# Routed expert products: three passes over high and low parts in place of one float32 product

**Profiler page.** One profiled execution on the slowest core, in us unless ns is written; L12 is line 12 of the kernel. 1 busy time (PEld: TensorE's weight loads), 2 busy tenths in 40 slices (PEclk: granted clock), 3 DMA queues, 4 the chain that ended last, 5 costly groups with the idle time before them and its releaser, 6 DMA issues.

```text
span 3954.2 us, 45367 instructions
## 1 busy us (share of the span) xinstructions
PE 3569.1 (90%) x14248; PEld 2207.6 (56%) x14248; DVE 1170.8 (30%) x2319; ACT 755.9 (19%) x1339; POOL 507.1 (13%) x418
## 2 busy tenths in 40 slices
PE   7899999999988999999999499999998899999984
PEld 3478777897534444444444248777853444444442
DVE  2242341232412222222222345243332222222223
ACT  2342231211111111111111234232211111111111
POOL 0000300000011111211211200200001121112112
PEclk9989999999989999999989799899989999999997
DMA  6310103433259999999998410102326999999996
GB/s 225 97 33 27 62 22 105 135 118 140 93 204 314 299 312 303 319 313 317 320 297 283 156 44 6 56 17 82 105 99 231 309 310 301 305 304 321 314 303 194
DMA packets 221226, 771.06 MB, mean 195 GB/s; under 512 B 37330, under 2 KB 85620, under 8 KB 166980
## 3 DMA queue, kind: packets, MB, share of 16 engines
q1 hardware_dynamic: 174420, 596.12, 41.5%
q0 software_dynamic: 46704, 173.50, 17.5%
HBM read 671.68 MB, written 97.88 MB: 195 GB/s over the span
## 4 chain that ended last, share of the span: by engine, by line
PE 60%; DMA 28%; DVE 5%; issue 3%; ACT 1%; POOLq 1%; SPq 0%; DVEq 0%; POOL 0%; ACTq 0%
DMA acc<-region_q,idx 14%; DMA region_c<-h_rows,idx 13%; PE ps L783 9%; PE ps L719 6%; PE ps L690 6%; PE ps L697 5%; PE ps L698 5%; PE ps L699 5%; PE ps L890 5%; PE ps L909 4%; PE ps L747 4%; PE ps L983 3%; PE ps L1000 2%; PE ps L811 1%; DVE region_q L1430 1%
## 5 line engine op out<-in xcount | busy, mean ns | idle before, releaser
L719 PE MATMUL ps<-con,region_c 128*128 128x128 f32 x2342 | 392.0, 304 | 190.0 <-DMA region_c<-h_rows,idx 163.7
L719 PEld LDWEIGHTS ps<-con,region_c 128*128 128x128 f32 x2342 | 334.2, 179 | 400.7 <-DMA region_c<-h_rows,idx 218.6
L747 PE MATMUL ps<-region_k,region_q 128*128 128x512 f32 x1136 | 502.5, 595 | 1.8 <-DVE region_q L1389 1.8
L747 PE MATMUL ps<-region_v,region_q 128*128 128x512 f32 x1120 | 492.4, 592 | 0.8 <-DVE region_q L1389 0.8
L1050 ACT ACTIVATE region_q<-ps 128x512 f32<-128x512 f32 (+2 forms) x310 | 195.2, 630 | 902.6 <-PE ps L783 513.5
L747 PEld LDWEIGHTS ps<-region_k,region_q 128*128 128x128 f32 x1136 | 211.9, 192 | 241.7 <-issue 241.7
L747 PEld LDWEIGHTS ps<-region_v,region_q 128*128 128x128 f32 x1120 | 207.9, 191 | 235.4 <-issue 234.4
L1765 POOL DMA_INDIRECT region_c<-h_rows,idx x145 | 142.6, 984 | 1338.7 <-DVE idx L1384 1207.7
L783 PE MATMUL ps<-region_k,region_c 128*128 128x512 f32 x568 | 299.8, 677 | 1.0 <-DVE region_c L1401 1.0
L783 PE MATMUL ps<-region_v,region_c 128*128 128x512 f32 x560 | 286.7, 659 | 1.0 <-DVE region_c L1401 1.0
L699 PE MATMUL ps<-region_x_split,ring_split 128*128 128x384 f32 (+2 forms) x800 | 284.8, 356 | 0.0
(11 more groups left out here) (268 smaller groups left out, 4398.2 us busy)
## 6 DMA issues: line engine op xcount, KB each, us to landing
region_k<-in_w_exp_gate SPq DMA_DIRECT2D x71, 1024.0 KB
region_k<-in_w_exp_up SPq DMA_DIRECT2D x71, 1024.0 KB
region_k<-in_w_exp_down SPq DMA_DIRECT2D x71, 1024.0 KB, 8.0
region_v<-in_w_exp_gate SPq DMA_DIRECT2D x70, 1024.0 KB
region_v<-in_w_exp_up SPq DMA_DIRECT2D x70, 1024.0 KB
region_v<-in_w_exp_down SPq DMA_DIRECT2D x70, 1024.0 KB, 8.0
ring<-in_w_mod SPq DMA_DIRECT2D x24, 2048.0 KB, 8.0
ring<-in_w_in SPq DMA_DIRECT2D x26, 1024.0 KB, 5.5
```

The lines of the kernel that those rows point to most:

```text
L719: last = nc.tensor.transpose(ps[0:t.shape[1], at:at + t.shape[0]], t, ident[0:t.shape[0], 0:t.shape[0]])
L747: last = mm(m_gu[s], xgT[:, s, k, :], wgu[s][:, :, k, :], start=k == 0, stop=k == DK - 1)
```

**Timings so far.**

| what | us |
|---|---|
| median of 3 runs | 3968.25 (3947.91 to 4012.96) |
| the profiled execution (its own time is among the three above, not marked) | span 3954.2 |
| TensorE busy (PE) | 3569.1 (90%) |
| VectorE busy | 1170.8 (30%) |
| ScalarE busy | 755.9 (19%) |
| GpSimd busy | 507.1 (13%) |
| one float32 matmul of 512 columns, L747, mean from start to modelled end | 0.595 |

**Task.**

```python
def moe_ffn(h, w_router, router_bias, w_eg, w_eu, w_ed, w_sg, w_su, w_sd):   # h (T, 1024)
    ...          # sigmoid scores, group-limited top 8 of 64 experts, weights wts
    # rows sorted by expert, each expert padded to blocks of MOE_BLOCK = 128 rows
    def expert_block(args):
        tok, e = args
        xb = h_pad[tok]                                                # (128, 1024)
        return (jax.nn.silu(xb @ w_eg[e]) * (xb @ w_eu[e])) @ w_ed[e]  # 1024 -> 256 -> 1024
    y = lax.map(expert_block, (row_tok.reshape(n_blocks, MOE_BLOCK), block_e)).reshape(n_rows, D)
    routed = jnp.zeros((T + 1, D), h.dtype).at[row_tok].add(y * row_w[:, None])[:T]
    shared = (jax.nn.silu(h @ w_sg) * (h @ w_su)) @ w_sd
    return routed + shared
```

**Patch.** Every operand of the routed products is split into a high part (the value copied to fp32r) and a low part (the value less its high part), and each float32 product becomes three passes: high by high, low by high, high by low. The high parts of the weights are made by ScalarE in the space of the ring of panels (gu_hi, dn_hi), the low parts by VectorE (gate and up) and GpSimd (down) in the place of the loaded weights. The tokens and the hidden rows are split out of PSUM by ScalarE (high) and VectorE (low). ScalarE alone now moves the results out of PSUM. The diff, cut to its core (the views of the buffers, the semaphores' names and the prologues' first steps are partly left out):

```diff
         hTb = C[:, 3200:3712].rearrange("p (a n) -> p a n", a=2)
+        hT_hi = C_r[:, 3200:3712].rearrange("p (a n) -> p a n", a=2)
+        hT_lo = HT_r[:, 2048:2560].rearrange("p (a n) -> p a n", a=2)
         oh = C[:, 3712:4480].bitcast(BF16).rearrange("p (a t s) -> p a t s", a=2, t=NT)
-        xgT = Q[:, 0:2048].rearrange("p (a k s) -> p a k s", a=2, k=DK)
+        xT_hi, xT_lo = (v[:, 0:2048].rearrange("p (a k s) -> p a k s", a=2, k=DK) for v in (Q_r, HT_r))
         yb = Q[:, 2048:4096].rearrange("p (a n) -> p a n", a=2)
         WSL = [K, VY]
         wgu = [w[:, 0:4096].rearrange("p (g k n) -> p g k n", g=2, k=DK) for w in WSL]
         wdn = [w[:, 4096:6144].rearrange("p (c n) -> p c n", c=2) for w in WSL]
+        wgu_lo = [w[:, 0:4096].rearrange("p (g k n) -> p g k n", g=2, k=DK) for w in (K_r, VY_r)]
+        wdn_lo = [w[:, 4096:6144].rearrange("p (c n) -> p c n", c=2) for w in (K_r, VY_r)]
+
+        def gu_hi(l, s):
+
+            at = SLOT * ((panel_no["router", l] + s) % RING)
+            return ring_r[:, at:at + 4096].rearrange("p (g k n) -> p g k n", g=2, k=DK)
+
+        def dn_hi(l, s):
+
+            at = SLOT * (panel_no["shd", l] % RING) + 2048 * (1 - s)
+            return ring_r[:, at:at + 2048].rearrange("p (c n) -> p c n", c=2)
+
         comb = [w[:, 2048 * i:2048 * i + 2048].rearrange("p (a n) -> p a n", a=2) for w in WSL for i in range(3)]
...
-                def gate_up(s, turns, n):
-                    pe.wait_ge(sl[f"wgu{s}"], 32 * turns)
-                    pe.wait_ge(sl["xgT_a"], n + 1)
-                    pe.wait_ge(sl["xgT_b"], n + 1)
+                def gate_up(s, n):
+                    high, low = gu_hi(l, s), wgu_lo[s]
+                    pe.wait_ge(sl["x_low"], n + 1)
                     for k in range(DK):
-                        last = mm(m_gu[s], xgT[:, s, k, :], wgu[s][:, :, k, :], start=k == 0, stop=k == DK - 1)
+                        if k % 4 == 0:
+                            pe.wait_ge(sl["gu_low"], 2 * n + 1 + k // 4)
+                        mm(m_gu[s], xT_hi[:, s, k, :], high[:, :, k, :], start=k == 0, stop=False)
+                        mm(m_gu[s], xT_lo[:, s, k, :], high[:, :, k, :], start=False, stop=False)
+                        last = mm(m_gu[s], xT_hi[:, s, k, :], low[:, :, k, :], start=False, stop=k == DK - 1)
                     last.then_inc(sl["gu_done"], 1)
 
...
                             n, s = UNROLL * m + r + 1, (r + 1) % 2
                             half = UNROLL // 2 * m
                             with pe.If(n < n_blocks):
-                                gate_up(s, half + (r + 1) // 2 + 1, n)
+                                gate_up(s, n)
                                 turn_tokens(1 - s, 16 * (half + (r + 2) // 2 + 1))
                                 pe.wait_ge(sl["idx_ready"], n + 2)
                                 slots_of(r + 1, n + 3)
                             with pe.If(n <= n_blocks):
-                                pe.wait_ge(sl[f"wdn{1 - s}"], 16 * (half + r // 2 + 1))
-                                pe.wait_ge(sl["hT_ev"], n)
-                                pe.wait_ge(sl["y_a"], n)
-                                pe.wait_ge(sl["y_b"], n)
+                                pe.wait_ge(sl["dn_low"], n)
+                                pe.wait_ge(sl["hT_low"], n)
+                                pe.wait_ge(sl["y_out"], n)
+                                high, low = dn_hi(l, 1 - s), wdn_lo[1 - s]
                                 for side in range(2):
+                                    o, a, b = m_y[:, 512 * side:512 * side + 512], 512 * side, 512 * side + 512
                                     for cc in range(2):
-                                        last = mm(m_y[:, 512 * side:512 * side + 512], hTb[:, 1 - s, cc * P:cc * P + P],
-                                                  wdn[1 - s][:, cc, 512 * side:512 * side + 512], start=cc == 0, stop=cc == 1)
+                                        xh, xl = hT_hi[:, 1 - s, cc * P:cc * P + P], hT_lo[:, 1 - s, cc * P:cc * P + P]
+                                        mm(o, xh, high[:, cc, a:b], start=cc == 0, stop=False)
+                                        mm(o, xl, high[:, cc, a:b], start=False, stop=False)
+                                        last = mm(o, xh, low[:, cc, a:b], start=False, stop=cc == 1)
                                 last.then_inc(sl["dn_done"], 1)
...
-            def moe(l):
+            def moe(l, part):
                 sl = L[l]
-                act.wait_ge(tab_ready, l + 1)
-                n_blocks = act.value_load(tab[0:1, 2 * TABN:2 * TABN + 1], min_val=1, max_val=max_blocks(l))
-
-                def tokens(s, count):
+                if part == "turns":
+                    act.wait_ge(tab_ready, l + 1)
+                    n_blocks = act.value_load(tab[0:1, 2 * TABN:2 * TABN + 1], min_val=1, max_val=max_blocks(l))
+
+                def gate_up_high(s, n, turns):
+
+                    act.wait_ge(sl[f"wgu{s}"], 32 * turns)
+                    for k in (0, 4):
+                        copy(gu_hi(l, s)[:, :, k:k + 4, :], wgu[s][:, :, k:k + 4, :]).then_inc(sl["gu_high"], 1)
+
+                def down_high(s, n, turns):
+
+                    act.wait_ge(sl[f"wdn{s}"], 16 * turns)
+                    copy(dn_hi(l, s), wdn[s]).then_inc(sl["dn_high"], 1)
+
+                def tokens_high(s, count):
                     act.wait_ge(sl["tr_done"], count)
-                    copy(xgT[:, s, 0:4, :], m_tr[:, 0:512].rearrange("p (k s) -> p k s", k=4)).then_inc(sl["xgT_a"], 1)
+                    copy(xT_hi[:, s, :, :], m_tr.rearrange("p (k s) -> p k s", k=DK)).then_inc(sl["x_high"], 1)
 
                 def silu(s, count):
                     act.wait_ge(sl["gu_done"], count)
                     A_(s1[:, s, :], m_gu[s][:, 0:DE], ACT.Silu).then_inc(sl["silu_done"], 1)
 
-                act.sem_inc(sl["y_a"], 1)
-                tokens(0, 1)
+                def hidden_high(s, n):
+                    act.wait_ge(sl["hT_done"], n + 1)
+                    copy(hT_hi[:, s, :], m_h).then_inc(sl["hT_high"], 1)
+
+                if part == "first":
+                    gate_up_high(0, 0, 1)
+                    return
+                act.sem_inc(sl["y_out"], 1)
+                tokens_high(0, 1)
+                gate_up_high(1, 1, 1)
                 silu(0, 1)
-                tokens(1, 2)
+                tokens_high(1, 2)
+                down_high(0, 0, 1)
+                hidden_high(0, 0)
                 with act.Fori(0, max_turns(l) // UNROLL) as m:
                     with act.If(UNROLL * m < n_blocks):
                         for r in range(UNROLL):
                             n, s = UNROLL * m + r + 1, (r + 1) % 2
+                            half = UNROLL // 2 * m
+                            with act.If(n + 1 < n_blocks):
+                                gate_up_high(1 - s, n + 1, half + (r + 2) // 2 + 1)
                             with act.If(n < n_blocks):
                                 silu(s, n + 1)
-                                tokens(1 - s, n + 2)
+                                tokens_high(1 - s, n + 2)
+                                down_high(s, n, half + (r + 1) // 2 + 1)
                             with act.If(n <= n_blocks):
                                 act.wait_ge(sl["dn_done"], n)
-                                act.wait_ge(sl[f"scat{1 - s}"], 16 * (UNROLL // 2 * m + r // 2 + 1))
-                                copy(yb[:, 1 - s, 0:512], m_y[:, 0:512]).then_inc(sl["y_a"], 1)
+                                act.wait_ge(sl[f"scat{1 - s}"], 16 * (half + r // 2 + 1))
+                                copy(yb[:, 1 - s, :], m_y).then_inc(sl["y_out"], 1)
+                            with act.If(n < n_blocks):
+                                hidden_high(s, n)
...
+                    if n == len(active(l)) - 2:
+                        last.then_inc(drained["act"], 1)
+                        last = None
+                        moe(l, "first")
                 elif kind == "moe":
-                    moe(l)
+                    moe(l, "turns")
...
-                def tokens(s, count):
-                    dve.wait_ge(sl["tr_done"], count)
-                    vec.tensor_copy(xgT[:, s, 4:8, :], m_tr[:, 512:1024].rearrange("p (k s) -> p k s", k=4))\
-                        .then_inc(sl["xgT_b"], 1)
+                def gate_up_low(s, n):
+
+                    for i, k in enumerate((0, 4)):
+                        dve.wait_ge(sl["gu_high"], 2 * n + 1 + i)
+                        tt(wgu_lo[s][:, :, k:k + 4, :], wgu[s][:, :, k:k + 4, :], gu_hi(l, s)[:, :, k:k + 4, :],
+                           ALU.subtract).then_inc(sl["gu_low"], 1)
+
+                def tokens_low(s, count):
+                    dve.wait_ge(sl["x_high"], count)
+                    tt(xT_lo[:, s, :, :], m_tr.rearrange("p (k s) -> p k s", k=DK), xT_hi[:, s, :, :], ALU.subtract)\
```

(50 more changed lines are left out.)

**Outcome.** Slower: a run takes 9.1% more time than it did.

The changed kernel takes 4385.9 us (median of 4 runs, 4321.01 to 4434.7) against 3990.61 us before (4 runs, 3947.91 to 4099.21). The ratio is 1.091, with a 95% interval of 1.079 to 1.103; it compares the undisturbed runs of both, 4321.01 and 4344.43 us of the changed kernel. The profiled execution took 4321.01 us, its span is 4319.1 us. It is slower, by 9% of 3968 us or some 360 us, five times the 71 us that were forecast.

The account below looks back on a forecast made before the run. The DMA, 0.95 busy, was taken as the bound at 13.5 us a turn, with TensorE nearly as full. Later reloads were to add 0.5 us a turn, 141 x 0.5 = 71 us, so 4040 us, range 3885 to 4200.

Parts of the forecast that it names:

- the 71 us that were forecast: Expert loops: 0.5 us a turn more (14.0 us) over 141 turns, 71 us in all, giving 4040 us.
- What bounds the kernel: Expert loops: DMA at 0.95 share bounds the 13.5 us turn; 141 turns cannot shrink by more than some 95 us.
- The cost of the pieces: Per turn: ScalarE copies 1.9 us each, VectorE subtractions 2.3 each, GpSimd's about 6; gate/up passes near 0.22 us apart.
- TensorE's gain of 2.6 us a turn: Products: gate/up from 7.0 to 5.3 us, down from 3.5 to 2.7; 365 us if TensorE were the bound.
- no engine fills its 13.5 us with the new work: Expert loops: added copies and subtractions on ScalarE, VectorE and GpSimd leave every engine below 13.5 us a turn.
- VectorE was counted as undisturbed by GpSimd: Splitting: VectorE's two gate/up weight subtractions taken at 2.3 us each, with GpSimd's 2,048-wide one at about 6 us.
- the weights' buffer is held for 13.6 us in place of 7: Gate/up weights: splitting, token wait and products hold the buffer 13.6 us, so reloads start later and the DMA gets idle stretches.
- TensorE's clock falls when it is idle: Expert loops: idle over 2.8 us lowers the clock and doubles passes; if low in most turns, 15 us a turn, 4180 us.
- The other side: Expert loops: shorter products let DMA close its last 5%, 12.8 us a turn, about 3870 us; faster by over 2%: 0.15.

**Why the prediction was wrong.**

The forecast was 4040 us (3885 to 4200), a little slower; measured were 4385.9 us (median of 4 runs), 9.1% over the kernel before, outside the range. A turn is one pass of an expert loop, one block of 128 rows; it was forecast to grow by 0.5 us and grew by 2.6. The adding DMA is the indirect DMA by which GpSimd adds a block's 128 result rows to acc; the gather is the one that fetches a block's 128 token rows.

The main cause. GpSimd's new 2,048-wide subtraction (4.54 us) stands between the gather's issue and the adding DMA's issue, inside a ring, a loop of waits that closes once a turn: adding DMA lands (8.8 us), VectorE writes the next index into the column that this DMA read (0.9), gather issued (1.7), subtraction (4.5), next adding DMA (0.2), together 16.1 us, in place of a turn of 13.5. 141 turns x 2.6 us are the 365 us by which the span grew. With the subtraction moved to VectorE alone the kernel took 4006 us, ratio to before 1.004 (0.999 to 1.009). With the subtraction left on GpSimd but put behind the adding DMA, it took 4144 us and a turn 14.7 us. With all work as in the changed kernel and only the index columns doubled from four to eight, so that the index no longer waits for the last adding DMA, the turn fell from 16.1 to 14.3 us (one run).

Point by point:

- What bounds the kernel: the DMA, 0.95 busy, with TensorE nearly as full. Right in that the traffic counts: with seven eighths of the down loads left out, the kernel before fell from 13.5 to 11.8 us a turn, with TensorE busy 498 of 500 us at a granted clock of 1.00 (0.95 with all loads). But a full DMA was not all of it. The chain of waits of the kernel before ran through two DMA flights, the adding DMA (28.9% of it from 1500 to 2000 us) and the gather (26.8%), which shorter products do not shorten; of products it held mainly the down ones (17.9%).
- The cost of the pieces: right for ScalarE (1.91 us), VectorE (2.28 us alone) and TensorE's gate/up passes (0.227 us apart where 0.22 was said). Most down passes ran at the lower clock level, 0.43 us apart, so TensorE's gain of 2.6 us a turn did not come: it was busy 12.5 us a turn before and after, and 11.0 us with the subtraction on VectorE. GpSimd's subtraction was put at 6 us and is 4.54.
- That no engine fills its 13.5 us with the new work, from which the prediction went on to the weights' buffers alone. This is the step that failed. The work of an engine was summed and found to fit, and the place of the new piece in that engine's order was not asked for. GpSimd was busy only 47% of the time in the loop (237 of 500 us), but the subtraction sat in a ring through VectorE and a DMA flight that had little slack: in the kernel before, the same ring took 12.4 us where nothing else held it, against a mean turn of 13.5, and 11.5 us by the flight of the changed kernel. The subtraction took 4.5. The page of the kernel before already showed the adding DMA as the largest piece of the chain of waits, 14% of the span.
- VectorE was counted as undisturbed by GpSimd, although the trace before had a sum of VectorE over 1,024 columns at 2.91 us in the mean beside GpSimd's sum of that width, where its fastest was 1.23 us. In the changed kernel VectorE's one-hot comparison takes 5.6 us where it took 0.96. This alone did not set the turn: with the adding DMA issued ahead of the subtraction the hold-up remained (4.5 us a turn) and the turn fell to 14.7 us. With the subtraction on VectorE and the hold-up gone it was 13.7. How much of that last 1.0 us is the hold-up is not shown, as TensorE's waits for GpSimd's low part (1.3 us a turn) went with it. The Trainium skill, "SBUF — State Buffer", section "SBUF: two separate sides", has VectorE and GpSimd share one pair of ports under an exclusive lock held for a whole instruction, for VectorE operations with two SBUF inputs against a GpSimd operation that reads SBUF. By that rule the trace agrees: two VectorE subtractions of 4.5 us took 8.8 us around one of GpSimd.
- That the weights' buffer is held for 13.6 us in place of 7, so that reloads start later. The mechanism is there and was under-sized, but it was not what set the time. In the changed kernel ScalarE waited for weights only 54 us in all. With the subtraction on VectorE the hold was 16.3 us with 9.8 us of load, together two turns, and ScalarE waited for each landing. It may be what kept that kernel from using its shorter products: with seven eighths of the down loads left out it came to 12.8 us a turn, the float32 kernel to 11.8. But with all loads its chain of waits had the adding DMA as its largest piece (42.3% from 1500 to 2000 us) and no weights' load; with seven eighths of the down loads left out the adding DMA had 22.0% of it and the up weights' loads 14.8%. No run parts the two.
- That TensorE's clock falls when it is idle. It fell, from 0.95 to 0.85 in the loops. The 2.8 us of idle time were read from one gap of the kernel before; in the changed kernel down passes ran at the lower level after gaps of 1.68 and 0.84 us (from 1911.7 to 1915.4 us). The lower clock did not set the 16.1 us, since no product is in the ring; with the subtraction on VectorE the clock was 0.88 at 13.7 us a turn.
- The other side, 3870 us if shorter products let the DMA close its last 5%, came in no run. It lay just outside the stated range.

**What to carry to other kernels.**

When work is put on an engine that looks idle, write down between which two of its instructions it goes, and follow the waits from there until they come back: the length of that ring, with DMA flights in it, counts, not the engine's busy share. The slack is the turn less the ring, and is read from the chain of waits before the change, where the DMA flights are those of that kernel. If only an engine off the products is free for the work, put it behind what others wait for, and see that it does not hold up its neighbour; here VectorE, which waited 2.3 us a turn for the adding DMA, did it in 2.3 us, and the time was that of the kernel before. And where the chain of waits goes through DMA flights, look how much of it is products before they are made shorter.

**What the runs showed of the hardware.**

- Beside an operation of GpSimd that reads SBUF, an operation of VectorE with two SBUF inputs was lengthened here, by up to about the whole length of GpSimd's. A bf16 comparison of VectorE with two SBUF inputs rose from 0.96 to 5.6 us beside a float32 subtraction of GpSimd (4.5 us), and to 4.5 us beside a scaling of GpSimd with one input (4.8 us). In the changed kernel the record of the held-up comparison starts 0.42 us ahead of GpSimd's and ends 0.8 us behind it:

```profile
1909.49 5.80 DVE L1426 TENSOR_TENSOR region_c<-con,posm 128x768 bf16 x1 [1.03 <-issue]
```

```profile
1909.91 4.55 POOL L1830 TENSOR_TENSOR region_k_split<-region_k,ring_split 128x2048 fp32r<-128x2048 f32 x1
```

- The same 2,048-wide float32 subtraction takes 4.54 us on GpSimd and 2.28 us on VectorE. The Trainium skill, "GPSIMD Engine Reference", section "8. Key points", calls VectorE about twice as fast for elementwise work; the two rows agree.
- An adding indirect DMA of 128 rows of 4 KB took 8.9 us from issue to landing in the changed kernel (median from 1500 to 2000 us, 7.4 to 10.0), at 263 GB/s in all, and 9.2 us in the kernel before, at 314 GB/s. In the other kernels that load all their weights the medians of that stretch lay between 6.8 and 10.9 us. As a link of this ring it outweighs any instruction.
